# Router over x with its 20 columns stationary, mixed weights as fill, blocks that end without a GpSimd drain, and the last two residual tiles scaled by ScalarE

## The diff under test

- `route_x`: the router's 20 columns are stationary and two tiles of x (256 tokens) stream, eight float32 matmuls for a pair of tiles instead of sixteen; the result (20 x 256) is copied to SBUF and turned back by two small float32 matmuls with an identity (`route_back`).
- The build's order gives these jobs the place of their pair instead of the last place, no longer puts them behind the mixed weights, and assumes 20 us for the load that the mixed weights wait for.
- Each block ends with `no_gpsimd_drain=True`. The first four gathers of token rows are issued by GpSimd at the end of the forgetting block, behind a wait for the stores and the indices, and no longer at the start of the next.
- GpSimd's norm of a tile is done in two halves of 512 columns; for the last two tiles ScalarE makes the first of its two steps.

```diff
         if st["last"]:
-            job("DVE", ("evac", u), 0.75, [("value", g)] + [("evac", u - 1)] * (u >= 1))
+            job("DVE", ("evac", u), 0.75, [("value", g)] + [("evac", u - 1)] * (u >= 1) + [("o", 2 * (5 - st["i"]) + 1)] * (st["i"] <= 5))
+    job("SP", ("wot", 0), 0.1, [])
...
     for k in range(8):
-        job("PE", ("m", k), 0.5, [("m", k - 1)] * (k >= 1), 0.0)
+        job("PE", ("m", k), 0.5, [("m", k - 1)] if k else [("wot", 0)], -10.0)
+    job("SP", ("wo", 0), 0.1, [("m", 7)])
     job("DVE", ("keep_m", 0), 2.0, [("m", 7)])
     for p in range(16):
         a, b = 4 * (p // 2) + 3, 4 * (p // 4) + 3
         home = [("score", 30 + 60 * (p // 2))] if p < 4 else [chunks[sum(len(weigh_chunks(i)) for _, i in units[:8 * (p // 4)]) - 1], ("score", last_of[8 * (p // 4) - 1])]
-        job("SP", ("xt", p), 0.5, [("x", p - 2, 3)] * (p >= 2))
         job("SP", ("home", p), 0.5, home)
-        for k in range(4):
-            job("PE", ("x", p, k), 0.47, ([("x", p, k - 1)] if k else [("xt", p), ("m", 7)] + [("x", p - 1, 3)] * (p >= 1)), 100.0 + p)
-        job("DVE", ("keep_x", p), 0.25, [("x", p, 3)])
+        if p % 2 == 0:
+            n = p // 2
+            for h in range(2):
+                job("SP", ("xt", n, h), 0.5, [("x", n - 1, 4 * h + 3)] * (n >= 1))
+            for k in range(8):
+                job("PE", ("x", n, k), 0.48, [("x", n, k - 1)] * (k >= 1) + [("xt", n, k // 4)] * (k % 4 == 0) + [("back", n - 1)] * (n >= 1 and k == 0), 2 * n + 0.2)
+            job("DVE", ("keep_g", n), 0.45, [("x", n, 7)] + [("keep_x", n - 1)] * (n >= 1))
+            job("PE", ("back", n), 0.7, [("keep_g", n)], 2 * n + 0.1)
+            job("DVE", ("keep_x", n), 0.25, [("back", n)])
         job("PE", ("o", p), 0.65, [("evac", a)] + [("o", p - 1)] * (p >= 1) + [("logit", p - 2)] * (p >= 2), p + 0.5)
         job("DVE", ("keep_o", p), 0.75, [("o", p)])
         for k in range(8):
-            job("PE", ("project", p, k), 0.45, [("project", p, k - 1)] if k else [("keep_o", p), ("home", p)] + [("project", p - 1, 7)] * (p >= 1), p)
+            job("PE", ("project", p, k), 0.45, [("project", p, k - 1)] if k else [("keep_o", p), ("home", p)] + [("wo", 0)] * (p == 0) + [("project", p - 1, 7)] * (p >= 1), p)
             if k % 4 == 3:
...
@@ -472,7 +480,7 @@
                     left = [kh for _, kh in waiting]
                     last_job = {blk: max(k for k, j in enumerate(jobs) if j[0] == blk) for blk in range(8)}
 
-                    with nc.Block() as block:
+                    with nc.Block(no_gpsimd_drain=True) as block:
                         @block.sync
                         def _(e):
                             def fetch(n):
...
@@ -1068,10 +1076,11 @@
                     OF = [sb(c1, "OF%d" % i, [128, 2, 512], BF16) for i in range(2)]
                     OTt = [sb(c1, "OTt%d" % i, [128, 8, 128], BF16) for i in range(2)]
                     gbf = sb(c1, "gbf", [128, 1024], F32)
-                    xT = [sb(c1, "xT%d" % i, [128, 8, 128], F32) for i in range(2)]
+                    xT = [sb(c1, "xT%d" % i, [128, 4, 256], F32) for i in range(2)]
+                    GT = [sb(c1, "GT%d" % i, [128, 256], F32) for i in range(2)]
                     mix3 = sb(c1, "mix3", [128, 8, 60], BF16)
                     taken_l = [sb(c1, "taken%d" % i, [128, 20], F32) for i in range(2)]
-                    hmf = sb(c1, "hmf", [128, 1024], F32)
+                    hmf = sb(c1, "hmf", [128, 512], F32)
                     mix = hmf[:, 0:160].rearrange("p (c n) -> p c n", c=8)
                     hmf_ok = sem(c1, "hmf_ok")
                     hmb = sb(c1, "hmb", [128, 1024], BF16)
...
@@ -1182,19 +1192,23 @@
                                     e.wait_ge(s["scored"], 31 + 60 * (p // 2))
                                 fetch(p)
 
-                            def turned_x(p):
-                                if p >= 2:
-                                    e.wait_ge(x_done, p - 1)
-                                e.dma_start(out=xT[p % 2][:].rearrange("p c t -> p (c t)"), in_=xT_d[tile_at(p)]).then_inc(xT_in[p % 2], 16)
-
-                            for kind, p, _ in order["SP"]:
+                            def turned_x(n, h):
+                                if n >= 1:
+                                    e.wait_ge(x_done, 3 * (n - 1) + h + 1)
+                                e.dma_start(out=xT[h][:].rearrange("p c t -> p (c t)"), in_=xT_d[2 * (7 - n) + h]).then_inc(xT_in[h], 16)
+
+                            for job in order["SP"]:
+                                kind, p = job[0], job[1]
+                                if kind in ("wot", "wo"):
+                                    continue
                                 if kind == "xt":
-                                    turned_x(p)
+                                    turned_x(p, job[2])
                                 elif kind == "home":
                                     home(p)
                                 else:
                                     store(p)
-                                if (kind, p) == ("xt", 2):
+                                if job[0:3] == ("xt", 0, 1):
+                                    e.dma_start(out=idf[:], in_=identf_d).then_inc(const_in, 16)
                                     e.dma_start(out=gbf[:], in_=g_ffn.broadcast_to([128, 1024])).then_inc(const_in, 16)
                                     e.dma_start(out=ustrict, in_=ustrict_d).then_inc(const_in, 16)
                                     e.dma_start(out=onesb, in_=onesb_d).then_inc(const_in, 16)
...
                                     e.wait_ge(hm_out, 16 * p)
-                                    e.wait_ge(hmb_ok, p)
-                                e.tensor_scalar(out=hmf[:], in0=x2t[tk], scalar1=ssc[:, tk:tk + 1], scalar2=None, op0=ALU.mult).then_inc(hmf_ok, 1)
-                                e.wait_ge(hmf_ok, p + 1)
-                                e.tensor_tensor(out=hmb[:], in0=hmf[:], in1=gbf[:], op=ALU.mult).then_inc(hmb_ok, 1)
+                                    e.wait_ge(hmb_ok, 2 * p)
+                                for hf in range(2):
+                                    half = slice(512 * hf, 512 * hf + 512)
+                                    if hf:
+                                        e.wait_ge(hmb_ok, 2 * p + 1)
+                                    if p < 14:
+                                        e.tensor_scalar(out=hmf[:], in0=x2t[tk][:, half], scalar1=ssc[:, tk:tk + 1], scalar2=None, op0=ALU.mult).then_inc(hmf_ok, 1)
+                                    e.wait_ge(hmf_ok, 2 * p + hf + 1)
+                                    e.tensor_tensor(out=hmb[:, half], in0=hmf[:], in1=gbf[:, half], op=ALU.mult).then_inc(hmb_ok, 1)
 
                             e.reg_mov(bcreg, 2047)
                             e.reg_mov(bcreg_y, 4095)
...
@@ -1226,7 +1245,7 @@
                                 e.dma_start(out=wo[:, c, :], in_=wot_d[:, c, :]).then_inc(wot_in, 16)
                             e.wait_ge(mixed, 1)
                             for c in range(8):
-                                e.wait_ge(s["powered"], 18 + 4 * c)
+                                e.wait_ge(s["powered"], 22 + 2 * c)
                                 e.dma_start(out=wo[:, c, :], in_=w_out[:, c, :]).then_inc(wo_in, 16)
                             normed = 0
                             for g in range(52, NS):
...
-                            e.wait_ge(widx_ok, 1)
+                            e.wait_ge(index_ok, 1)
                             weight_rows(e, wgb_d, 0, wg0, w0_in[0])
                             weight_rows(e, wub_d, 0, wu0, w0_in[1])
+                            e.wait_ge(hm_out, 16 * 16)
+                            e.wait_ge(index_ok, 2)
+                            for t in range(4):
+                                token_rows(e, t)
 
                         @block.scalar
                         def _(e):
...
 
+                            def scaled(p):
+                                tk = tile_at(p)
+                                e.wait_ge(rooted, p + 1)
+                                for hf in range(2):
+                                    e.wait_ge(hmb_ok, 2 * p + hf)
+                                    e.activation(out=hmf[:], in_=x2t[tk][:, 512 * hf:512 * hf + 512], func=AF.Copy,
+                                                 scale=ssc[:, tk:tk + 1]).then_inc(hmf_ok, 1)
+
                             for kind, n, _ in order["ACT"]:
                                 if kind == "exp":
                                     power(n)
@@ -1285,6 +1316,8 @@
                                     square(n)
                                 else:
                                     root(n)
+                            scaled(14)
+                            scaled(15)
 
                         @block.vector
...
 
-                            def keep_x(p, bank):
-                                e.wait_ge(x_done, p + 1)
```

(62 more changed lines are left out.)

8 lines of the change are left out of this document (4 added, 4 removed).

## The computation

```python
x   = x + jnp.concatenate([o_d, o_f], axis=-1) @ w_out[l]
hm  = _rmsnorm(x, norm_ffn_g[l]).reshape(B * S, D)          # x * rsqrt(mean(x*x)) * g
g_logits = hm @ router_group_w + router_group_b             # 4 columns
e_logits = hm @ router_expert_w + router_expert_b           # 16 columns
# top-1 group, then top-2 experts in it; each token goes through its two experts
```

## The kernel as it stood

| what | value |
|---|---|
| time, median of 3 runs | 1486.4 us (1476.93 to 1535.84) |
| profiled execution, time | 1473.06 us |
| span of its slowest core | 1471.4 us |
| spans of the cores | 1432.2 to 1471.4 us |
| PE busy | 1191.9 us (81%) |
| ACT busy | 761.8 us (52%) |
| DVE busy | 728.2 us (49%) |
| POOL busy | 427.9 us (29%) |
| forgetting block | from 677.0 to 1105.8 us of the span |

### Its profile

The page is one execution under the profiler, slowest core; times in us unless marked ns, Lnnn a source line. Parts: engine busy times, 40 slices in busy tenths (PEclk is TensorE's granted clock), DMA queues, the critical chain, the costliest instruction groups (busy, mean ns, idle before and its releaser), DMA issues. The chain is left out here.

```text
span 1471.4 us, 32096 instructions; the slowest of 8 cores (1432.2 to 1471.4 us)
## 1 busy us (share of the span) xinstructions
PE 1191.9 (81%) x11335; PEld 690.5 (47%) x11335; DVE 728.2 (49%) x1604; ACT 761.8 (52%) x1035; POOL 427.9 (29%) x468
## 2 busy tenths in 40 slices
PE   0899997999999969993999988987645999998500
PEld 0344443666666624442665545444422455666400
DVE  2476662556565661113415446678852333333288
ACT  2254445999999912222868888997201222222132
POOL 0244442111111101111002222443634355555210
PEclk9999998999999989996858898999866999999855
DMA  9566543566565537776446765755215578999697
GB/s 181 134 156 138 132 92 57 75 82 78 73 81 81 74 60 79 79 84 116 114 87 114 130 107 94 139 80 117 65 57 192 202 237 284 317 303 330 215 328 319
DMA packets 75535, 209.17 MB, mean 142 GB/s; under 512 B 12396, under 2 KB 19436, under 8 KB 67184
## 3 DMA queue, kind: packets, MB, share of 16 engines
q0 software_dynamic: 55936, 153.14, 51.3%
q1 hardware_dynamic: 19440, 53.91, 11.8%
HBM read 240.84 MB, written 84.41 MB: 221 GB/s over the span
## 5 line engine op out<-in xcount | busy, mean ns | idle before, releaser
L1262 ACT ACTIVATE s_PTf<-pair 128x1024 bf16<-128x1024 f32 (+1 forms) x288 | 273.4, 1001 | 65.7 <-PE pair L371 58.8
L352 ACT ACTIVATE s_PT<-pair 128x1024 bf16<-128x1024 f32 (+1 forms) x288 | 261.5, 1032 | 6.3 <-PE pair L371 5.8
L371 PE MATMUL pair<-s_QT,s_KT 64*128 64x256 bf16 (+1 forms) x2304 | 239.6, 286 | 26.7 <-ACT s_PTf L1262 9.6
L843 PE MATMUL bank<-s_V,s_PT 128*128 128x129 bf16 x2240 | 177.6, 222 | 5.8 <-DVE s_PT L362 5.7
L843 PEld LDWEIGHTS bank<-s_V,s_PT 128*128 128x128 bf16 x2240 | 128.2, 98 | 65.1 <-issue 64.5
L1514 PE MATMUL bank<-s_Vp,s_PTf 128*128 128x65 bf16 x2240 | 131.9, 207 | 16.1 <-DVE s_PTf L362 10.9
L1514 PEld LDWEIGHTS bank<-s_Vp,s_PTf 128*128 128x128 bf16 x2240 | 95.8, 105 | 87.2 <-issue 87.1
L371 PEld LDWEIGHTS pair<-s_QT,s_KT 64*128 64x128 bf16 x2304 | 76.3, 95 | 112.8 <-issue 76.7
L317 PE MATMUL bank<-s_Oflat,s_hT 128*128 128x512 bf16 x512 | 122.1, 383 | 0.0
L1305 DVE TENSOR_TENSOR s_Vp<-s_V,s_eb 128x1040 bf16<-128x1040 bf16 (+1 forms) x80 | 94.5, 1216 | 7.7 <-PEq L882 7.7
L1693 ACT ACTIVATE s_sg<-pair 128x288 f32<-128x288 f32 (+7 forms) x64 | 28.2, 444 | 124.3 <-PE pair L317 110.6
(11 more groups left out here) (289 smaller groups left out, 1944.8 us busy)
## 6 DMA issues: line engine op xcount, KB each, us to landing
s_Oflat<-xb SPq DMA_DIRECT2D x36, 512.0 KB, 5.4
wg_scratch<-wg POOLq DMA_DIRECT2D x64, 256.0 KB, 5.2
wu_scratch<-wu POOLq DMA_DIRECT2D x64, 256.0 KB, 5.2
wd_scratch<-wd POOLq DMA_DIRECT2D x64, 256.0 KB, 5.0
s_xT<-xT SPq DMA_DIRECT2D x16, 512.0 KB, 5.2
out<-s_xgT SPq DMA_DIRECT2D x16, 512.0 KB, 8.4
hm_scratch<-s_hmb SPq DMA_DIRECT2D x16, 256.0 KB, 2.3
s_wdb<-ys_scratch POOLq DMA_DIRECT2D x4, 1024.0 KB, 21.7
```

The lines of the kernel that those rows point to most:

```text
L352: e.activation(out=PT[:, g % RING, :].rearrange("p (z n) -> p z n", z=2)[:, :, 0:n], in_=pairs[g % 2][:, :].rearrange("p (z n) -> p z n", ...
L371: mm = e.matmul(out=banks[2 * (g % 2) + z][:, k * 256:(k + 1) * 256 - q0], lhsT=KT[64 * z:64 * z + 64, kb // 8, st["d"], (kb % 8) * 128:(k ...
L843: mm = e.matmul(out=banks[4 + 2 * (u % 2) + z][:, q * 129:(q + 1) * 129], lhsT=PT[:, g % RING, at0:at0 + 128], rhs=V[:, st["kb"] + k, st[" ...
L1262: e.activation(out=PT[:, g % RINGF, :].rearrange("p (z n) -> p z n", z=2)[:, :, 0:n], in_=pairs[g % 2][:, :].rearrange("p (z n) -> p z n", ...
```

## Measured

Run time went down by 3.7%.

The changed kernel takes 0.9634 of the time before, 95% interval 0.9537 to 0.9730: faster, by some 54 us of 1480. In some executions of most of the kernels one die ran slower, and all ratios and all times of the whole kernel given from here on leave these out (with them the median of the changed kernel is 1517.6 us). Two executions of the changed kernel are left, 1423.06 and 1430.78 us. The profiled one took 1423.06 us, against 1473.06 us.

What follows compares the result with a forecast made beforehand. The whole row of blocks sets the end; in the forgetting block TensorE, not ScalarE, sets the pace for long stretches at the low clock. Terms of 11, 10, 10, 10, 6 and at most 1 sum to 48 us: 1486.4 to about 1439, range 1412 to 1468.

Steps and rivals of the forecast that it cites:

- The stop at the block's start: Forgetting block's start: scores can run during TensorE's 15.4 us wait for the mixed weights' operand; 11 us counted, since x must land too.
- Less TensorE work: x router in the forgetting block: a pair of tiles takes 4.5 instead of 7.2 us; 21 us less TensorE work, 10 counted.
- The clock: Forgetting block: dense narrow float32 matmuls lower the clock, ScalarE loses 7 of 20 us over about three stretches; 10 us back.
- The barriers: Two barriers where TensorE waits 8.6 and 6.7 us: without the drain 2 to 3 us each, a gain of 10 us.
- The gathers: End of the forgetting block: first gather starts within 1 us of the indices, ready at 1105.8, not at 1112.97; gain 6 us.
- ScalarE's share of the last two tiles: ScalarE's halves save GpSimd time off the path; at most 1 us, by less contention for VectorE.
- The way to a loss: Ordered jobs wait for x, 2 to 4 us per pair, clock falls anyway: about 1475 us; loss needs stalls over 40 us; slower 0.04.

## Afterwards

### Why the prediction was right, and which of its steps were not

I forecast 1439 us, 1412 to 1468, from 1486.4 us, or 0.968 of it. Measured was 0.9634 (0.9537 to 0.9730), 1432 us on that base. The direction and the two main mechanisms, the stop and the low clock, were right; that the sum came so near is luck. A term of 10 us for less TensorE work was worth nothing, the barriers and gathers gave less than I counted, and the stop and the clock gave more.

**The main cause.** The forgetting block became 42.0 us shorter in the mean of the cores (420.8 to 378.8 us), and the mean span of the cores 42.9 us. TensorE's busy time among the exponentials fell by 19.7 us (298.2 to 278.5), because its clock no longer falls to 1.2 GHz for long; its standing still fell by 16.3 us, of which 14.6 are the stop for the mixed weights' operand (15.9 to 1.3); the stretch with the barrier ahead of them fell by 5.3 us. The experiments bear the three out. With the changed kernel's order alone put back to the old rules the block took 398.0 us (19.2 more, with 22.5 us more of the stop), with the old form of the x router alone 392.2 us (13.4 more, 10.3 of it busy time), with both 405.3 us (26.5 more), with drains and late gathers alone 382.7 us (3.9 more).

**The stop at the block's start.** I took 11 of its 15.4 us, since x must land too. The wait went from 15.9 to 1.3 us in the mean, and x does not hold TensorE back in the changed kernel (0.3 us of such waits at most on any core, and 2.4 us at most for the mixed weights' operand). The term was too small by some 4 us. Putting the old order back cost more than that, 19.2 us without the drains and 16.0 with them (a block of 398.7 against 382.7 us), since without the barrier's drain the stop itself is longer (23.8 us).

**Less TensorE work.** This step was wrong. I priced an old tile at 3.58 us, from a row at the end of the block, where the granted clock was 0.50. At the full clock both tiles of a pair take 3.73 us together in one piece, not 7.2; the new form takes 3.63 us and some 0.6 us to turn back. Between scores and values an eighth of the pair takes 0.53 us from its start to that of the next job in the old form and 0.54 in the new. There is no saving; the 10 us that I counted for it do not exist. On the core of the kernel before that kept its clock best (0.94 over the exponentials), TensorE was busy for 278.3 us, as in the changed kernel.

**The clock.** I said that the low clock comes where narrow float32 matmuls are packed, and counted 10 us of ScalarE's time back. The place was right and the size too small: TensorE's busy time fell by 19.7 us. The old form alone put back lowered the mean clock while exponentials ran from 0.95 to 0.97 down to 0.87 to 0.93 and cost 13.4 us. Packing alone is not enough, though: two of the eight cores before went through the same fill at the full clock, and with form and order both put back no core had a long fall from 720 to 800 us. With the order put back (with and without the drains), a stretch of 20 us at a clock of 0.5 from 720 to 800 us showed on none of 16 cores with the new form, on two of 16 with the old form, and on six of eight in the kernel before. As the mean of the cores over the whole kernel, the clock was 0.927 to 0.936 in 15 executions of five kernels with the new form, 0.914 to 0.922 in 14 of three with the old form put back, and 0.902 to 0.910 in 17 of the kernel before. On the worst core before, ScalarE did 19.6 us less work in 65 us at a mean clock of 0.55 than in the same 65 us after. In these falls TensorE was busy without a pause at 1.2 GHz, and the 2.4 GHz came back when the packed narrow jobs ended. The Trainium skill, "TensorE: Matmul & The Clock Gate", section "What's actually happening", says that "the default state is throttled, and activity releases the throttle", with two states of 1.2 and 2.4 GHz. The trace agrees in the two levels (0.50 and 1.00). It does not bear out that activity alone releases the throttle: a TensorE without any idle time stayed at the lower level for 20 to 55 us, and here the measurement decides.

**The barriers.** I forecast 10 us from leaving out GpSimd's drain at two barriers, 6.7 us ahead of the forgetting block and 8.6 us behind differential attention. The wait ahead of the forgetting block fell from 6.7 to 1.1 us, the one ahead of differential attention from 2.5 to 1.1, the one behind differential attention not at all, 8.6 both times. There I took the line that released TensorE for the cause of its wait. The barrier's own rows before show why (source view of that line: first start, duration in ns):

```profile
L742 POOLq DRAIN  x1: 7747/7747/7747, 510.8 to 510.8; - x1
...
L742 DVEq DRAIN  x1: 19/19/19, 523.0 to 523.0; - x1
```

GpSimd had drained by 518.5 us; VectorE came at 523.0, after the last norm of the attention's output. The drain was not what ended last there. And what the other barriers gave is in part taken back at the next wait: with the old order and the new form, barrier and stop together were 25.2 us with the drains and 24.9 without.

**The gathers.** I forecast 6 us from issuing the first gathers of token rows at the end of the forgetting block. The first one starts 0.95 us behind the indices instead of 7.38 on the slowest core, and instead of 5.9 in the mean of the cores. Drains and late gathers together, put back, cost 0.5% by the ratios (0.9685 against 0.9634, with intervals that overlap), 7 to 9 us, where I had 16: the barrier that did not change is most of the difference.

**ScalarE's share of the last two tiles.** I forecast at most 1 us from it. With GpSimd scaling these tiles again, the time from the last exponential to the indices was 1.4 us longer; the whole kernel's time was too noisy to tell more.

**What stays open.** With form, order and drains all put back the kernel took 0.990 of the time before and its block 402.2 us, still 18.6 us under the 420.8 us of before, with a long fall of the clock on two cores instead of six. TensorE's busy time among the exponentials was 281.7 us there, 16.5 less than before, and the end behind the last exponential 5.7 us shorter. So most of it is again the clock, and why the clock fell so much longer before is not shown. Moving the output weights' loads to their new place in the kernel before did not help (eight cores with a fall, 430.1 us), but it also made x late (5.4 instead of 0.6 us of waits for it). Left are the x jobs by pairs instead of by single tiles, with a pause between pairs, the constants loaded earlier, the output weights' loads in their new place, and two rules of the new order that no run put back: a copy out of PSUM held behind the attention's part of the router, and 20 us assumed for the load of the output weights. None of these was tried by itself in the changed kernel.

**The way to a loss.** I had named one: that the ordered jobs wait for x at 2 to 4 us a pair. It did not happen: at most 0.3 us of such waits are left on any core.

### What to carry to other kernels

Read a matmul's price only together with the granted clock of its own stretch: the same packed job was 1.9 times as dear at 0.5 (3.58 us a tile against 3.73 us a pair), and a saving was booked that was none. Where float32 matmuls are fill, try both forms and look at the clock: here 256 columns streaming cost the same time as 20 columns over stationary x, and no long stretch at 1.2 GHz was left. A job whose operand comes by DMA needs that latency in the model that orders the work; and ahead of a barrier's drain, look which engine's drain came last before counting on it.

### What was not expected of the hardware

- TensorE, busy without a pause, stayed at 1.2 GHz for some 55 us (before, from about 725 to 780 us on cores 0, 2, 4 and 7), and rose to 2.4 GHz within 5 us once the packed narrow float32 matmuls ended. Core 1 of the same execution had no hole in its work there and went through the same fill at the full clock, 299 matmul records in 20 us (PE busy, PEclk):

```profile
720.00:740.00 20.00, 19.68 (x299) 1.00 0.68 133
```

- Taking the drain out of a barrier moved its cost rather than removing it, where a DMA was awaited right behind: with the new form in the old order, barrier and stop for the mixed weights' operand were 6.1 and 19.1 us with the drain, 1.1 and 23.8 us without it (means of the cores).
